# Queries and keys of a chunked retention layer projected one step ahead and transposed by DMA

**Profile.** The page is one execution under the profiler, slowest core; times in us unless marked ns, Lnnn a source line. Parts: engine busy times, 40 slices in busy tenths (PEclk is TensorE's granted clock), DMA queues, the critical chain, the costliest instruction groups (busy, mean ns, idle before and its releaser), DMA issues.

```text
span 812.6 us, 14018 instructions; the slowest of 8 cores (809.3 to 812.6 us)
## 1 busy us (share of the span) xinstructions
PE 783.9 (96%) x4948; PEld 422.2 (52%) x4948; DVE 352.3 (43%) x575; ACT 311.5 (38%) x630; POOL 197.0 (24%) x240
## 2 busy tenths in 40 slices
PE   3999999899999999999999999999999999999996
PEld 2786454455555454555555555555555544444444
DVE  4687667787787686422222222222222213322222
ACT  3487222455555566424344343434434111111111
POOL 5015116877865645200000101000000000000000
PEclk9999999999999999999999999999999999999999
DMA  8885957245656443155253342513120023233311
GB/s 176 164 253 127 190 88 134 72 148 143 166 136 136 123 127 79 53 166 101 52 93 64 68 88 53 104 27 53 27 42 11 3 79 105 113 121 105 121 59 65
DMA packets 38612, 81.95 MB, mean 101 GB/s; under 512 B 17088, under 2 KB 18880, under 8 KB 37776
## 3 DMA queue, kind: packets, MB, share of 16 engines
q1 hardware_dynamic: 29920, 53.12, 21.4%
q0 software_dynamic: 8400, 27.79, 20.3%
q10 hardware_dynamic: 224, 0.15, 0.1%
HBM read 85.70 MB, written 19.60 MB: 130 GB/s over the span
## 4 chain that ended last, share of the span: by engine, by line
PE 85%; issue 3%; DMA 3%; DVE 3%; ACT 2%; POOL 2%; DVEq 0%; SPq 0%; POOLq 0%; ACTq 0%
PE pb L1009 19%; PE pb L1013 19%; PE pb L1054 19%; PE pb L763 11%; PE pb L754 6%; PE pb L875 6%; DMA sb_X<-xp 2%; DMA sb_wd<-cwb 1%; POOL sb_gst L650 1%; PE pb L746 1%; ACT sb_gu L1146 1%; PE pb L1065 1%; PE pb L865 1%; DVE sb_ht L1347 1%; DVE sb_ht L1350 1%
## 5 line engine op out<-in xcount | busy, mean ns | idle before, releaser
L1009 PE MATMUL pb<-sb_xt,sb_gu 128*128 128x422 bf16 (+1 forms) x880 | 175.5, 342 | 1.4 <-DVE sb_wd L1415 1.4
L1013 PE MATMUL pb<-sb_xt,sb_gu 128*128 128x422 bf16 (+1 forms) x880 | 175.5, 342 | 0.0
L1486 DVE TENSOR_TENSOR sb_ht<-pb,sb_sgate 128x422 bf16<-128x422 f32 (+1 forms) x110 | 65.9, 599 | 248.5 <-PE pb L1013 243.9
L1054 PE MATMUL pb<-sb_wd,sb_ht 128*128 128x512 bf16 x704 | 152.1, 379 | 0.0
L1209 ACT ACTIVATE sb_sgate<-pb 128x422 f32<-128x422 f32 (+1 forms) x110 | 57.5, 523 | 181.9 <-PE pb L1009 181.9
L1009 PEld LDWEIGHTS pb<-sb_xt,sb_gu 128*128 128x128 bf16 x880 | 85.3, 97 | 73.0 <-issue 1.6
L1013 PEld LDWEIGHTS pb<-sb_xt,sb_gu 128*128 128x128 bf16 x880 | 85.4, 97 | 72.2
L763 PE MATMUL pb<-sb_ht,sb_xt 128*128 128x512 bf16 (+1 forms) x528 | 121.7, 383 | 0.7 <-DVE sb_X L1408 0.4
L1054 PEld LDWEIGHTS pb<-sb_wd,sb_ht 128*128 128x128 bf16 x704 | 68.9, 98 | 83.0
L754 PE MATMUL pb<-sb_xt,sb_wd 128*128 128x512 bf16 (+3 forms) x672 | 90.7, 294 | 2.3 <-DVE sb_xt L1261 2.3
L763 PEld LDWEIGHTS pb<-sb_ht,sb_xt 128*128 128x128 bf16 (+1 forms) x528 | 50.3, 99 | 56.4 <-issue 3.4
(11 more groups left out here) (133 smaller groups left out, 710.0 us busy)
## 6 DMA issues: line engine op xcount, KB each, us to landing
sb_X<-xp SPq DMA_DIRECT2D x32, 512.0 KB, 4.7
yp<-sb_X SPq DMA_DIRECT2D x32, 512.0 KB, 2.7
sb_gu<-gub POOLq DMA_DIRECT2D x22, 512.0 KB, 6.2
sb_X<-yp SPq DMA_DIRECT2D x16, 512.0 KB, 3.9
sb_wd<-wdb POOLq DMA_DIRECT2D x11, 512.0 KB, 8.2
sb_ht<-wretb POOLq DMA_DIRECT2D x4, 1024.0 KB, 23.7
sb_wd<-cwb POOLq DMA_DIRECT2D x12, 256.0 KB, 9.1
sb_wd<-srT SPq DMA_DIRECT2D x8, 256.0 KB, 3.0
```

Of the source, the lines that this page charges most:

```text
L1009: ins = e.matmul(PB[bg][:, :c1 - c0], lhsT=GU[:, f % 3, kc, 0:128], rhs=XT[:, kc, c0:c1], start=(kc == 0), stop=(kc == 7))
L1013: ins = e.matmul(PB[bu][:, :c1 - c0], lhsT=GU[:, f % 3, kc, 128:256], rhs=XT[:, kc, c0:c1], start=(kc == 0), stop=(kc == 7))
L1054: ins = e.matmul(PB[bk][:n, :], lhsT=HT[:, f, mcol(t):mcol(t) + n], rhs=WD[:, f, cb * 512:(cb + 1) * 512], start=(f == 0), stop=(f == NFF ...
L1486: e.tensor_tensor(out=HT[:, f, c0:c1], in0=PB[gu_banks(k)[1]][:, :c1 - c0], in1=sgate[:, k % 2, :c1 - c0], op=ALU.mult).then_inc(S["dve_ht ...
```

**Timings so far.**

| | us |
|---|---|
| median of 3 runs | 814.26 (814.15 to 814.7) |
| profiled execution, its own time | 814.5 |
| its span, slowest core | 812.6 (cores 809.3 to 812.6) |
| PE busy | 783.9 (96%) |
| DVE, ACT, POOL busy | 352.3, 311.5, 197.0 |
| granted TensorE clock, mean of each core | 0.995 to 0.999 |

**Task.**

```python
D_MODEL, BATCH, SEQ, DEC_BATCH, DEC_SEQ = 1024, 8, 2048, 128, 4
N_META, RET_HEADS, RET_HEAD_DIM, D_FF, CHUNK = 16, 8, 64, 2816, 128

def _retention_block(S, q, k, v, log_gamma):
    ...
    scores = jnp.einsum('nihd,njhd->nhij', q, k) * decay[None]
    intra = jnp.einsum('nhij,njhe->nihe', scores, v)
    cross = jnp.einsum('nihd,nhde->nihe', q * q_decay[None, :, :, None], S)
    S_new = (jnp.exp(L * log_gamma)[None, :, None, None] * S
             + jnp.einsum('njhd,njhe->nhde', k * k_decay[None, :, :, None], v))
    return intra + cross, S_new

def _layer(x, pos, ...):
    xn = _rmsnorm(x, norm1_g)
    z = xn @ w_in
    b_gate, c_gate, h, q, k, v, g = jnp.split(z, cuts, axis=-1)
    ...
    qh = _rope(q, pos)
    kh = _rope(k, pos) * (RET_HEAD_DIM ** -0.5)
    o, S_new = _retention(qh, kh, v, ret_state, log_gamma)
    o = ((o - mu) * lax.rsqrt(var + GN_EPS)) * ret_norm_g     # per head
    ret_out = jax.nn.silu(g) * o
    x = x + jnp.concatenate([conv_out, ret_out], axis=-1) @ w_out
    xn = _rmsnorm(x, norm2_g)
    x = x + (jax.nn.silu(xn @ w_gate) * (xn @ w_up)) @ w_down
```

**Change tried.** From the fourth step on (`QK_DMA` = 4), step i projects the queries and keys of tile i+1 instead of tile i; their rotation on VectorE and their sums on GpSimd move with them. The sums go side by side into one buffer of 1024 columns, and one DMA transpose issued by SP brings both into the transposed layout. There are two buffers of rows and two of transposed queries and keys, used in turn; the second ones lie in space that held states of the samples. The TensorE transposes and ScalarE's copy remain for the first three steps. Step 3 is written out: key projection of tile 4, scores of tile 3, query projection of tile 4, then the samples' output projection, with matching orders on VectorE and GpSimd.

```diff
@@ -139,6 +139,19 @@
 
 
 N2_DMA = NORD - 4
+
+
+QK_DMA = 4
+
+
+def qk_buf(i):
+
+    return 1 if i >= QK_DMA and i % 2 == 0 else 0
+
+
+def qk_turns(i, b):
+
+    return sum(1 for j in range(QK_DMA, i + 1) if qk_buf(j) == b)
 
 
...
@@ -299,9 +312,12 @@
 
     t1 = R3.f32(2 * 512).rearrange("p (r n) -> p r n", r=2)
     t2 = R3.f32(2 * 512).rearrange("p (r n) -> p r n", r=2)
-    vS = R3.bf(512); qrot = R3.bf(512); ktil = R3.bf(512); vbf = R3.bf(512)
-    QK = R3.bf(1024).rearrange("p (r h n) -> p r h n", r=2, h=4)
-    QT, KT = QK[:, 0], QK[:, 1]
+    vS = R3.bf(512)
+    rows_a = R3.bf(1024)
+    vbf = R3.bf(512)
+    QK = (R3.bf(1024).rearrange("p (r h n) -> p r h n", r=2, h=4),
+          S0B[:, 2:4, :].rearrange("p c n -> p (c n)").rearrange("p (r h n) -> p r h n", r=2, h=4))
+    qk_rows = (rows_a, S0B[:, 0:2, :].rearrange("p c n -> p (c n)"))
     PT = R3.bf(1024).rearrange("p (r h n) -> p r h n", r=2, h=4)
     cen = R3.f32(512)
...
+        def queries_of(i):
+            return qk_rows[qk_buf(i)][:, 0:512]
+
+        def keys_of(i):
+            return kS if i in (0, SIDX) else qk_rows[qk_buf(i)][:, 512:1024]
+
+        def qk_landed(w, i):
+
+            if qk_turns(i, qk_buf(i)):
+                w.wait_ge("d_qk%d" % qk_buf(i), 16 * qk_turns(i, qk_buf(i)))
+
+        def qk_ready(w, i):
+
+            if i < QK_DMA:
+                w.wait_ge("act_QK", i)
+            else:
+                qk_landed(w, i)
+
+        def qk_free(w, i):
+
+            if i == QK_DMA:
+                w.wait_ge("pe_pv", SIDX)
+            elif i == QK_DMA + 1:
+                w.wait_ge("pe_qtr", i - 2)
+                w.wait_ge("pe_ktr", i - 2)
+            elif i > QK_DMA:
+                qk_landed(w, i - 2)
+
         def x1_stored(w, j):
 
...
                     S["d_t2%d" % (j % 3)], 16)
+
+            def queries_keys(i):
+
+                n = rows(ORDER[i])
+                w.wait_ge("pool_q", i)
+                w.wait_ge("pool_k", updates(i))
+                w.wait_ge("pe_pv", i - 2 if i > QK_DMA else SIDX)
+                qk_free(w, i)
+                e.dma_start_transpose(out=QK[qk_buf(i)][:, :, :, :].rearrange("p r h n -> p (r h) n")[:, :, :n],
+                                      in_=qk_rows[qk_buf(i)][:n, :]).then_inc(S["d_qk%d" % qk_buf(i)], 16)
...
                     load_x(L_RES + i, x_rows(ORDER[i + 1]), rows(ORDER[i + 1]))
+                if i + 1 < NORD:
+                    queries_keys(i + 1)
                 c = i - SIDX - 2
...
@@ -553,15 +609,22 @@
             def q_sum(i):
                 n = rows(ORDER[i])
                 w.wait_ge("dve_rq", i)
-                w.wait_ge("pe_qtr", i - 1)
-                e.tensor_tensor(out=qrot[:n, :], in0=t1[:n, 0, :], in1=t2[:n, 0, :], op=ALU.add).then_inc(S["pool_q"], 1)
+                if i < QK_DMA:
+                    w.wait_ge("pe_qtr", i - 1)
+                else:
+                    qk_free(w, i)
+                e.tensor_tensor(out=queries_of(i)[:n, :], in0=t1[:n, 0, :], in1=t2[:n, 0, :], op=ALU.add).then_inc(S["pool_q"], 1)
 
             def k_sum(i):
                 n = kv_rows(i)
                 w.wait_ge("dve_rk", updates(i))
-                w.wait_ge("pe_ktr", i - 1)
-                w.wait_ge("pe_kv", updates(i - 1) if i else 0)
-                e.tensor_tensor(out=(kS if i == 0 else ktil)[:n, :], in0=t1[:n, 1, :], in1=t2[:n, 1, :],
+                if i < QK_DMA:
+                    w.wait_ge("pe_ktr", i - 1)
+                    w.wait_ge("pe_kv", updates(i - 1) if i else 0)
+                else:
+                    qk_free(w, i)
+                    w.wait_ge("pe_kv", updates(i - 2))
+                e.tensor_tensor(out=keys_of(i)[:n, :], in0=t1[:n, 1, :], in1=t2[:n, 1, :],
                                 op=ALU.add).then_inc(S["pool_k"], 1)
...
@@ -682,16 +745,20 @@
             q_sum(3)
             k_sum(3)
             for i in range(2, NORD):
-                if i > 3:
-                    q_sum(i)
+                if 3 < i < NORD - 1:
+                    q_sum(i + 1)
                 if i >= 4:
                     rsqrt2(i - 3)
-                if i > 3:
-                    k_sum(i)
+                if 3 < i < NORD - 1:
+                    k_sum(i + 1)
                 if i > 2:
                     gate_centred(i - 1)
                     gn_rsqrt(i - 1)
+                    if i == 3:
+                        k_sum(4)
                     state_decay(i - 1)
+                    if i == 3:
+                        q_sum(4)
                 if 0 <= i - SIDX - 2 < 8:
                     sample_decay(i - SIDX - 2)
...
@@ -821,15 +888,15 @@
                                            rhs=s0[:, h * 64:(h + 1) * 64], start=False,
                                            stop=(c == 7 and h == 7), skip_group_check=True)
                 else:
-                    w.wait_ge("act_QK", i)
+                    qk_ready(w, i)
                     w.wait_ge("act_Sbf", updates(i - 1))
                     for hp in range(4):
-                        ins = e.matmul(PB[7][:n, hp * 128:(hp + 1) * 128], lhsT=QT[:, hp, :n], rhs=Sbf[:, hp, :],
+                        ins = e.matmul(PB[7][:n, hp * 128:(hp + 1) * 128], lhsT=QK[qk_buf(i)][:, 0, hp, :n], rhs=Sbf[:, hp, :],
                                        start=False, stop=(hp == 3), skip_group_check=True)
                 ins.then_inc(S["pe_pv"], 1)
 
...
                 w.wait_ge("pool_k", updates(i))
                 w.wait_ge("dve_v", updates(i))
...
                 for hp in range(4):
-                    ins = e.transpose(out=pq[:, hp * 128:hp * 128 + n], in_=qrot[:n, hp * 128:(hp + 1) * 128],
+                    ins = e.transpose(out=pq[:, hp * 128:hp * 128 + n], in_=queries_of(i)[:n, hp * 128:(hp + 1) * 128],
                                       identity=ident[:n, :n])
                 ins.then_inc(S["pe_qtr"], 1)
                 w.wait_ge("pool_k", updates(i))
-                kk = kS if i == SIDX else ktil
+                kk = keys_of(i)
                 for hp in range(4):
                     ins = e.transpose(out=pq[:, 512 + hp * 128:512 + hp * 128 + n], in_=kk[:n, hp * 128:(hp + 1) * 128],
                                       identity=ident[:n, :n])
@@ -857,8 +924,9 @@
 
             def scores(i):
                 n = rows(ORDER[i])
-                w.wait_ge("act_QK", i)
+                qk_ready(w, i)
                 w.wait_ge("dve_sa", updates(i - 1))
+                QT, KT = QK[qk_buf(i)][:, 0], QK[qk_buf(i)][:, 1]
                 w.wait_ge("dve_pt", 2 * (i - 1))
                 for r in range(2):
                     for hp in range(4):
@@ -911,7 +979,7 @@
                 w.wait_ge("pool_km", c + 1)
                 w.wait_ge("pool_kz", 1)
                 w.wait_ge("dve_v", 1)
-                w.wait_ge("act_QK", c + SIDX + 1)
+                w.wait_ge("act_QK", min(c + SIDX + 1, QK_DMA - 1))
                 for h in range(8):
                     ins = e.matmul(PB[4][:, h * 64:(h + 1) * 64],
...
@@ -957,29 +1025,38 @@
             rows_tr(1)
             queries_keys_tr(3)
 
-            for i in range(3, NORD):
-                if i > 3:
-                    w.wait_ge("dve_xa0", i - 3)
-                    project(i, 0, 0, "pe_q")
+            w.wait_ge("dve_rk", updates(3))
+            project(4, 1, 1, "pe_k")
+            scores(3)
+            w.wait_ge("act_mixt", SIDX)
+            project(4, 0, 0, "pe_q")
+            w.wait_ge("dve_v", updates(3))
+            w.wait_ge("dve_rk", updates(4))
+            w.wait_ge("dve_rq", 4)
+            out_proj_samples()
+            sample_products(1)
+            w.wait_ge("act_sg", 3)
+            rows_tr(2)
+            values_and_state(3)
+
+            for i in range(4, NORD):
+                w.wait_ge("dve_xa0", i - 3)
+                if i + 1 < NORD:
+                    project(i + 1, 0, 0, "pe_q")
+                if i > 4:
                     values_and_state(i - 1)
-                    w.wait_ge("dve_rk", updates(i - 1))
-                    w.wait_ge("dve_xa1", i - 3)
-                    project(i, 1, 1, "pe_k")
-                    w.wait_ge("dve_v", updates(i - 1))
-                    project(i, 2, 2, "pe_v")
-                    w.wait_ge("act_mixt", i - 2)
-                    project(i, 3, 3, "pe_g")
-                    queries_keys_tr(i)
-                w.wait_ge("dve_rq", i)
-                if i - 2 == SIDX:
-                    w.wait_ge("dve_rk", updates(i))
-                    out_proj_samples()
-                else:
-                    out_proj(i - 2, 0)
+                w.wait_ge("dve_xa1", i - 3)
+                if i + 1 < NORD:
+                    project(i + 1, 1, 1, "pe_k")
+                w.wait_ge("dve_v", updates(i - 1))
+                project(i, 2, 2, "pe_v")
+                w.wait_ge("act_mixt", i - 2)
+                project(i, 3, 3, "pe_g")
+                w.wait_ge("dve_rq", min(i + 1, NORD - 1))
+                out_proj(i - 2, 0)
```

(88 more changed lines are left out.)

**Predicted.** TensorE was taken as nearly always busy at 2.4 GHz, with a chain through the other engines nearly as long as a step. Gains of 1.7 + 0.1 + 0.3 = 2.1 us gave 812.2 us, range 810.2 to 814.8.

**After the run.** Change in run time: +0.37%.

The kernel got slower: 817.44 us, median, against 814.17 us. The ratio is 1.0037 with a 95% interval of 1.0026 to 1.0048. The profiled execution's span on its slowest core went from 812.6 to 815.7 us; its own time was 817.55 us. TensorE's busy time fell a little, from 783.9 to 782.3 us, so the loss is idle time and clock. The medians in us hold every execution; the ratios leave out the few in which the cores of one die ran at a lower granted clock (964.52 us here).

The account below looks back on a forecast made before the run.

Parts of the forecast that it names:

- The step of the prediction that failed: Last step, without two projections: it waits for masked scores, so it gains nothing.
- Transposes taken out of the steps: Steps without TensorE transposes (0.44 us each): six with sample products gain 1.7 us together, seven later ones 0.1 us.
- Third step written out: Third step: 3 us idle before samples' output projection; 1.2 us gained at full clock or 0.5 us lost, middle 0.3 us.
- No wait for the DMA transposes: In the steps, the DMA replacing TensorE transposes has almost a whole step to land, so no wait expected.
- The forecast of the other side: Third step: longer idle time drops the clock over two projections, step chain gives nothing back, 816 us; slower 0.13.

**Why the forecast of a faster kernel was wrong.**

**Main cause.** The change does two projections (3.41 us of TensorE) of each tile one step early, so the last step has 16 projection matmuls where it had 32. The step of the prediction that failed is the last step's. It was put at nothing, because it would wait for masked scores, while the third step was counted without the 3.41 us of projections done ahead in it. That adds up only if the last step gets shorter by those 3.41 us and the last transposes. It did not get shorter: from one transpose of normed rows to the next it took 12.20 us, before 12.22. TensorE idled twice in it. The first wait, 1.52 us, was indeed for masked scores, which VectorE reaches only after normed rows and a residual half. The second, 2.10 us, the prediction did not have: ScalarE first scales a block of feed-forward weights (3.3 us), then squares and scales an earlier tile's rows, and only then squares the centred rows that the group norm waits for. That queue was there before, hidden behind the projections. After these two waits and a further one of 1.41 us, which both kernels have, TensorE's granted clock was 0.50. The first gate and up products took 2.97 and 2.90 us instead of 1.59 each. Of the 3.1 us by which the span grew, 0.50 was there when the first gate product started and 2.65 came while it and the up product ran. That is core 7, the slowest; over the eight cores the low clock there cost 1.3 to 2.7 us.

The windows view of both kernels shows the clock there. Columns are the stretch, its length, busy time of the five engines with instruction counts, granted TensorE clock, DMA share and GB/s; the first fence is the changed kernel, the second the one before. Both are full of matmuls for 4.54 us; 14 were done at clock 0.50, 37 at 1.00 (the 37 have short ones among them).

```profile
324.46:329.00 4.54, 4.54 (x14) 1.92 (x15) 0.45 (x1) 2.62 (x4) 0.55 (x1) 0.50 0.29 115
```

```profile
323.96:328.50 4.54, 4.54 (x37) 2.73 (x38) 1.66 (x3) 2.76 (x4) 0.55 (x1) 1.00 0.31 119
```

Two runs show this cause; their ratios are to the kernel before on their own chip (814.36 us there), and what they gained is reckoned by the ratios. With the weight scaling moved one step earlier, and everything else of the change in place, the kernel took 813.66 us (ratio 0.9986 where the change alone had 1.0037), 4.2 us less. The same move in the kernel before changed nothing that can be told from noise (813.94 us, ratio 0.9994). With 16 useless matmuls put into the idle time and no wait of the other engines removed, the changed kernel took 814.99 us (ratio 1.0005), 2.6 us less: that part is the clock. The Trainium skill says in "TensorE: Matmul & The Clock Gate", Part 1, that the throttled clock is the default state and that activity releases it. The changed kernel's trace agrees with the second half: the low clock that the idle time left behind gave way, with matmuls back to back, to 1.00 from 330 us on.

The wait for masked scores is a part of the cause that no run took away. With the scaling moved, the last step took 9.94 us on the cores whose clock stayed up, so 2.26 of the borrowed 3.41 us came back, and the 1.52 us were still idle.

**Transposes taken out of the steps: right in kind, too small in size.** I had said that each removed group holds up TensorE for 0.44 us but that a chain over GpSimd and VectorE lets a step gain about 0.3 us where sample products run, and next to nothing later; 1.8 us in all. The steps with sample products went from 12.39 to 12.10 us (177.03 to 189.42 before, 180.11 to 192.21 after), now paced by VectorE's residual half. The six of them gained 1.60 us together, where I had put 1.7. The seven steps after them gained 1.25 us, where I had put 0.1. 0.74 us of that came in two steps that had been longer in the kernel before, 12.60 and 12.47 us from one key projection to the next (263.06, 275.66, 288.13), and that took 12.23 and 12.10 us afterwards. ScalarE scales a block of weights from 261.93 us on there, 3.30 us, so its queue may have held these steps too; whether its copy of 1.01 us being gone or something else shortened them was not tested. In all the steps gained 2.85 us of the 5.7 us that thirteen groups of transposes had taken.

**Third step written out: nearly right on the slowest core.** I had expected some 3 us of idle time before the samples' output projection, because VectorE rotates the queries last, and a result between 1.2 us gained and 0.5 us lost with the clock. It idled 2.60 us, the projection ran at half clock, and the step gained 3.41 - 3.37 = 0.04 us. That holds for core 7, where the query projection of the kernel before ran at half clock as well. It did so on two of the eight cores, and the low clock in the changed kernel's third step came on seven. With matmuls filling that idle time the kernel took 816.55 us (ratio 1.0022), 1.2 us less, which the intervals do not quite separate from none.

**No wait for the DMA transposes: right.** They took 4.8 to 4.9 us (medians) from issue to landing, and no wait of a matmul is put down to one. With the weight scaling moved, the changed kernel lost its whole deficit with all of them still in place, so they are not the cause.

**The forecast of the other side** named the third step's idle time as the way to a slower kernel, with 816 us. The direction and a lowered clock were right, and the third step may hold 1.2 us of the loss, but the larger part was the last step.

Put together on core 7: +3.41 us of work done ahead, -0.04 in the third step, -2.85 in the steps, -0.02 in the last step, +2.65 by the clock, 3.15 us in all, where the span shows 3.1.

**What to carry to other kernels.**

When a pipeline is skewed by one step, work is borrowed from the last step; the gain exists only if the last step gets shorter by it, so read the chain of the last step with that work taken out, weight preparation on the other engines included. Look at every core, as the slowest one need not be like the rest: here it had paid for a low clock in the third step before the change, and most others had not. Count idle time of TensorE twice: as itself, and by what the next matmuls cost if the clock falls. Work that the stages ahead can hide, like scaling of weights for the next stage, belongs in a step where TensorE has enough to do.

**What the runs showed of the hardware.**

- An idle time of 1.52 us, and 8 us later two of 2.10 and 1.41 us with only four transposes between them, were followed by a low clock (1.2 GHz) on all eight cores, for about 5 us on the slowest: the first gate product took 2.82 to 2.97 us, the up product 1.59 to 3.02 us, at full clock 1.59 each. One wait of 1.41 us after dense work was not, on any core. One of 1.52 us alone was followed by the low clock on four cores of eight (16 matmuls in 4.92 to 5.30 us instead of 3.62), with the weight scaling moved. One of 1.70 us in the third step of the kernel before was, on two of eight. I had expected the clock to fall only after the longer wait of the third step.
- Useless matmuls in idle time made the kernel faster by 2.6 us in the last step and, less surely, by 1.2 us in the third. With them the matmuls behind the idle time ran at full clock on all eight cores.
- A DMA transpose of 128 rows of 1024 bf16 into the layout for queries and keys took 4.8 to 4.9 us to land, and the one of the same size that was there before 3.1 us, both medians, in the same kernel. Why they differ was not looked into.
